# Weight slots that hold one part of the contraction of all experts of a pass, in the first two and the last two passes of a mixture-of-experts stage

## The diff under test

In the first two passes (`MIXED = 2`) a slot of the first weight holds, for every expert of the pass, one part of the contraction; in the last two (`MIXED_W2 = 11`) the same is done for the second weight. TensorE waits for one slot, multiplies what it holds for all the experts, and then waits for the next. A mixed slot comes in by one transfer for each expert, and a slot of the first weight is freed when its own matmuls have ended. The transposes of the combine weights move from before the first pass into it, and write four copies, one in each strip of 32 partitions; `b2` is loaded in four strips likewise, and its product is issued strip by strip.

```diff
+MIXED = 2
+MIXED_W2 = NPASS - 2
+def pieces(place):
+    t, part, _ = PLACES[place]
+    return LANES[SEQ[t]] if (t < MIXED if part < 2 else t >= MIXED_W2) else 1
+def arrivals(place):
+    return sum(16 * pieces(p) for p in range(place % MRING, place + 1, MRING))
+def w1_done(passes):
+    return passes + MIXED
...
-        b2 = at(M0 + 4096, D)
+        b2 = at(M0 + 4096, 2, P)
...
         def expert_freed(xp, place):
-            t, part, _ = PLACES[place]
-            return (xp.g1_mm[0], t + 1) if part == 0 else (xp.g1_mm[1], t + 1) if part == 1 else (xp.g2_mm, 2 * (t + 1))
+            t, part, i = PLACES[place]
+            if part == 2:
+                return xp.g2_mm, 2 * (t + 1)
+            return xp.g1_mm[part], 2 * t + 1 + i if t < MIXED else w1_done(t + 1)
...
+                    def load_piece(place, j, expert):
+                        _, part, i = PLACES[place]
+                        w = SLOT // pieces(place)
+                        src = expert[part].rearrange("o p n -> p (o n)")
+                        sp_.dma_start(expert_slot(place)[:, j * w:(j + 1) * w], src[:, i * w:(i + 1) * w]).then_inc(
                             xp.marr[place % MRING], 16)
...
-                    pe.wait_ge(*nth(cmb_v, 1, l))
-                    for g in range(G):
-                        last = mm(ps[0:N_EXP, 0, g * P:(g + 1) * P], cmb[:, g, :], ident, start=True, stop=True)
-                    last.then_inc(ct_mm, 1)
                     pe.wait_ge(*nth(ld_b1, 32, l))
-                    pe.wait_ge(*nth(ct_ev, 1, l))
                     biases()
+                    def combine_transposes():
+                        pe.wait_ge(*nth(cmb_v, 1, l))
+                        for g in range(G):
+                            for j in range(4):
+                                last = mm(ps[32 * j:32 * j + 32, 4, g * P:(g + 1) * P], cmb[:, g, :], ident,
+                                          start=True, stop=True)
+                        last.then_inc(ct_mm, 1)
...
+                        def mixed_weights(part, k):
+                            each = 4 // n
+                            slot = arrived_slot(place + part * n + k // each).rearrange(
+                                "p (i k n) -> p i k n", i=n, k=each)
+                            return [{k + j: slot[:, i, j, :] for j in range(each)} for i in range(n)]
...
                         for part in range(2):
-                            w = weights(part)
+                            if t >= MIXED:
+                                w = weights(part)
                             for k in range(4):
+                                if t < MIXED and k % 2 == 0:
+                                    w = mixed_weights(part, k)
...
+                                if t < MIXED and k == 1:
+                                    last.then_inc(xp.g1_mm[part], 1)
                             last.then_inc(xp.g1_mm[part], 1)
...
                         last.then_inc(xp.sct_mm, 1)
-                        w = weights(2)
+                        if first:
+                            combine_transposes()
+                        if t < MIXED_W2:
+                            w = weights(2)
                         pe.wait_ge(xp.at_ev, q + 1)
-                        for h in range(2):
-                            pe.wait_ge((xp.xt_a, xp.xt_v)[h], q + 2)
-                            for f in range(4):
...
+                        groups = [range(4)] if t < MIXED_W2 else [range(f, f + 4 // n) for f in range(0, 4, 4 // n)]
+                        for fs in groups:
+                            if t >= MIXED_W2:
+                                w = mixed_weights(2, fs[0])
+                            for h in range(2):
+                                if fs[0] == 0:
+                                    pe.wait_ge((xp.xt_a, xp.xt_v)[h], q + 2)
+                                for f in fs:
...
-                    pe.wait_ge(*nth(ld_b2, 16, l))
-                    for k in range(KC):
-                        mm(ps[:, 4 + k // 2, (k % 2) * NT:(k % 2 + 1) * NT], b2[0:N_EXP, k * P:(k + 1) * P],
-                           ctT[0:N_EXP, :], start=False, stop=True, skip_group_check=True)
+                    pe.wait_ge(*nth(ld_b2, 64, l))
+                    for c in range(2):
+                        for j in range(4):
+                            r = slice(32 * j, 32 * j + 32)
+                            mm(ps[:, 4 + j, c * NT:(c + 1) * NT], b2[r, c, :], ctT[r, :], start=False, stop=True,
+                               skip_group_check=True)
...
-                    act.wait_ge(*nth(ct_mm, 1, l))
-                    A(ctT[0:N_EXP, :], ps[0:N_EXP, 0, 0:NT], ACT.Copy).then_inc(ct_ev, 1)
...
                         A(SCT[:, :], ps[:, 1, 0:NT], ACT.Copy).then_inc(xp.sct_ev, 1)
+                        if first:
+                            act.wait_ge(*nth(ct_mm, 1, l))
+                            A(ctT[:, :], ps[:, 4, 0:NT], ACT.Copy).then_inc(ct_ev, 1)
```

More of the change, by code:

```diff
@@ L136 @@
 PER_LAYER = {
-    "ada_mm": 12, "ada_sb": 3, "ada_tr": 3, "b1_in": 32, "b2_in": 16, "cckv_ckr_in": 32, "cdk_in": 16,
+    "ada_mm": 12, "ada_sb": 3, "ada_tr": 3, "b1_in": 32, "b2_in": 64, "cckv_ckr_in": 32, "cdk_in": 16,
     "cdv_in": 16, "cmb_rdy": 1, "conv_rdy": 1, "ct_evac": 1, "ct_mm": 1, "dn_rdy": 4, "exl_rdy": 1,
@@ L435, in expert_parts, with load_part @@
                             exp_w2[bass.ds(b, 1), :, :]
-                    def load_part(place, src):
-                        sp_.dma_start(expert_slot(place), src.rearrange("o p n -> p (o n)")).then_inc(
-                            xp.marr[place % MRING], 16)
+                    def load_piece(place, j, expert):
[3 more added lines that the diff above has]
+                        sp_.dma_start(expert_slot(place)[:, j * w:(j + 1) * w], src[:, i * w:(i + 1) * w]).then_inc(
+                            xp.marr[place % MRING], 16)
+                    def load_part(place, experts):
+                        _, part, i = PLACES[place]
+                        if pieces(place) > 1:
+                            for j, expert in enumerate(experts):
+                                load_piece(place, j, expert)
+                        else:
+                            sp_.dma_start(expert_slot(place), experts[i][part].rearrange("o p n -> p (o n)")).then_inc(
+                                xp.marr[place % MRING], 16)
                     def held_part(place):
-                        t, part, i = PLACES[place]
-                        load_part(place, expert_parts(COL[t] + i)[part])
+                        t = PLACES[place][0]
+                        load_part(place, [expert_parts(COL[t] + i) for i in range(2)])
                     last_pos = [s + RING * later_uses(s) for s in range(RING)]
@@ L481, in load_pair @@
                                 sp_.wait_ge(s, v)
-                                load_part(start + j, (first, second)[j % 2][j // 2])
+                                load_part(start + j, (first, second))
                         with sp_.Else():
@@ L486, in load_pair @@
                                 sp_.wait_ge(s, v)
-                                if j % 2 == 0:
-                                    load_part(start + j, first[j // 2])
+                                if pieces(start + j) > 1:
+                                    load_piece(start + j, 0, first)
+                                    sp_.sem_inc(xp.marr[(start + j) % MRING], 16)
+                                elif j % 2 == 0:
+                                    load_part(start + j, (first,))
                                 else:
@@ L503, in _ @@
                                 sp_.wait_ge(*expert_freed(xp, place - MRING))
-                                load_part(place, parts[i][part])
+                                load_part(place, parts)
                                 place += 1
                     def freed(passes):
-                        return [(xp.g1_mm[0], passes)] * 2 + [(xp.g1_mm[1], passes)] * 2 + [(xp.g2_mm, passes * 2)] * 2
+                        return [(xp.g1_mm[0], w1_done(passes))] * 2 + [(xp.g1_mm[1], w1_done(passes))] * 2 + [
+                            (xp.g2_mm, passes * 2)] * 2
                     n_extra = sp_.value_load(meta[0:1, 0:1], min_val=0, max_val=MAX_LOOP)
@@ L861, in _, with arrived_slot @@
                     gather(range(KC))
-                    pe.wait_ge(*nth(cmb_v, 1, l))
-                    for g in range(G):
-                        last = mm(ps[0:N_EXP, 0, g * P:(g + 1) * P], cmb[:, g, :], ident, start=True, stop=True)
-                    last.then_inc(ct_mm, 1)
                     pe.wait_ge(*nth(ld_b1, 32, l))
-                    pe.wait_ge(*nth(ct_ev, 1, l))
                     biases()
+                    def combine_transposes():
[5 more added lines that the diff above has]
+                        last.then_inc(ct_mm, 1)
                     def expert_pass(t, place, n, q, first=False):
```

(55 more changed lines are left out.)

## The program it belongs to

```python
def _moe(h, p):                       # 256 tokens of 1024, 32 experts of width 512, top 4
    logits = (t @ p['router_w'] + p['router_b']).astype(jnp.float32)
    top_v, top_i = lax.top_k(logits, TOP_K)
    w_top = jax.nn.softmax(top_v, axis=-1)
    combine = jnp.einsum('tk,tke->te', w_top, jax.nn.one_hot(top_i, N_EXPERTS, dtype=jnp.float32))
    def expert(acc, e):
        w1, b1, w2, b2, ce = e
        gu = t @ w1 + b1
        gate = jnp.minimum(gu[:, :D_EXPERT], SWIGLU_LIMIT)
        up = jnp.clip(gu[:, D_EXPERT:], -SWIGLU_LIMIT, SWIGLU_LIMIT)
        act = (up + 1.0) * (gate * jax.nn.sigmoid(SWIGLU_ALPHA * gate))
        return acc + ce[:, None] * (act @ w2 + b2), None
    ...
```

## Where the time went without the edit

| | |
|---|---|
| time, median of 3 runs | 1664.01 us (1663.6 to 1665.43) |
| the profiled execution's own time | 1662.52 us |
| its span | 1660.7 us |
| TensorE matmul busy | 1521.6 us, 92% of the span |
| VectorE busy | 567.1 us, 34% |
| ScalarE busy | 258.9 us, 16% |
| moved by DMA | 545.73 MB, mean 329 GB/s |
| chain that ended last | TensorE 74%, DMA 17%, VectorE 6% |

### Profiler output for the unedited kernel

How to read it: one execution, slowest core, us unless ns; L and a number is a source line. 1 busy time by engine, 2 the same in 40 slices (tenths; PEclk the granted TensorE clock), 3 DMA queues, 4 the chain that set the end, 5 groups by cost and what they waited for, 6 DMA issues and landing times.

```text
span 1660.7 us, 19622 instructions
## 1 busy us (share of the span) xinstructions
PE 1521.6 (92%) x8000; PEld 892.1 (54%) x8000; DVE 567.1 (34%) x1457; ACT 258.9 (16%) x581; POOL 3.8 (0%) x6
## 2 busy tenths in 40 slices
PE   6999999989999989686899999999899999897869
PEld 2756788774454434242448567887643544343424
DVE  2368326334531112010134782363436211111112
ACT  2044122121000001000030441220300100000001
POOL 0000000000000000000000000000000000000000
PEclk8999999999999999897999999999999999999979
DMA  9753713877899999999996446229679999999995
GB/s 394 270 199 125 294 67 137 337 327 304 348 432 429 430 431 430 430 431 430 429 417 234 156 158 260 110 94 388 276 304 393 430 429 431 430 431 430 431 431 238
DMA packets 48697, 545.73 MB, mean 329 GB/s; under 512 B 12704, under 2 KB 13472, under 8 KB 15584
## 3 DMA queue, kind: packets, MB, share of 16 engines
q1 hardware_dynamic: 39488, 539.95, 77.7%
q10 hardware_dynamic: 9120, 4.53, 1.0%
HBM read 542.06 MB, written 2.40 MB: 328 GB/s over the span
## 4 chain that ended last, share of the span: by engine, by line
PE 74%; DMA 17%; DVE 6%; issue 1%; SPq 1%; ACT 0%; ACTq 0%; DVEq 0%
PE ps L701 18%; PE ps L888 14%; DMA ring<-exp_w_dram 13%; PE ps L908 10%; PE ps L662 7%; PE ps L849 4%; PE ps L916 4%; PE ps L668 3%; DMA arena<-exp_w_dram 2%; PE ps L572 2%; DMA ring<-front_dram 2%; PE ps L638 1%; PE ps L857 1%; PE ps L633 1%; PE ps L599 1%
## 5 line engine op out<-in xcount | busy, mean ns | idle before, releaser
L888 PE MATMUL ps<-ring,arena 128*32 128x512 f32 (+2 forms) x1216 | 293.6, 622 | 33.3 <-DMA arena<-exp_w_dram 24.4
L888 PE MATMUL ps<-arena 128*64 128x512 f32 (+1 forms) x896 | 237.0, 631 | 13.7 <-DMA ring<-exp_w_dram 13.7
L888 PEld LDWEIGHTS ps<-ring,arena 128*32 128x32 f32 (+2 forms) x1216 | 90.0, 131 | 190.6 <-issue 189.1
L701 PE MATMUL ps<-hT,ring 128*128 128x256 f32 x768 | 171.4, 379 | 0.0
L908 PE MATMUL ps<-ring,arena 128*32 128x512 f32 (+1 forms) x704 | 152.6, 640 | 13.7 <-DMA ring<-exp_w_dram 13.7
L701 PEld LDWEIGHTS ps<-hT,ring 128*128 128x128 f32 x768 | 144.1, 190 | 19.4 <-issue 1.0
L701 PE MATMUL ps<-arena,ring 128*128 128x256 f32 x640 | 144.6, 380 | 2.9 <-ACT arena L1104 1.6
L908 PE MATMUL ps<-arena 128*64 128x512 f32 (+2 forms) x352 | 106.1, 640 | 26.2 <-DMA ring<-exp_w_dram 26.2
L888 PEld LDWEIGHTS ps<-arena 128*64 128x64 f32 (+1 forms) x896 | 68.9, 131 | 113.2 <-issue 113.2
L701 PEld LDWEIGHTS ps<-arena,ring 128*128 128x128 f32 x640 | 118.8, 190 | 19.0 <-issue 2.7
L849 PE MATMUL ps<-arena,hT 128*128 128x128 f32 x896 | 116.6, 286 | 12.1 <-DVE arena L1605 12.1
(11 more groups left out here) (281 smaller groups left out, 1384.2 us busy)
## 6 DMA issues: line engine op xcount, KB each, us to landing
ring<-exp_w_dram SPq DMA_DIRECT2D x118, 2048.0 KB, 23.2
arena<-exp_w_dram SPq DMA_DIRECT2D x77, 2048.0 KB, 24.8
ring<-front_dram SPq DMA_DIRECT2D x58, 2048.0 KB, 10.2
ring<-front_dram SPq DMA_DIRECT2D x2, 1152.0 KB, 20.3
ring<-front_dram SPq DMA_DIRECT2D x2, 1024.0 KB, 21.5
ring<-front_dram SPq DMA_DIRECT2D x2, 640.0 KB, 28.6
xT<-x_in_dram SPq DMA_DIRECT2D x1, 1024.0 KB, 4.9
arena<-lru_gate_w_dram ACTq DMA_DIRECT2D x4, 256.0 KB, 18.8
```

Of the source, the lines that this page charges most:

```text
L701: last = mm(out, slot[:, k, cols], src[:, k, :], start=k == 0, stop=k == nk - 1)
L888: last = mm(ps[c, h, :], xTg[:, 4 * part + k, c], w[i][:, k, h * 512:(h + 1) * 512], start=False, stop=True, skip_group_check=True)
```

## On the chip

Run time went down by 0.7%.

The kernel takes 1652.96 us (median of four runs, 1649.64 to 1653.93) beside 1664.06 us before (1663.6 to 1665.43): a ratio of 0.993 with a 95% interval of 0.9918 to 0.9942, 11.1 us less. The profiled execution has a span of 1650.5 us, 10.2 us shorter.

A forecast was written before the change was run, and what follows sets the result against it. Transfers at 430 GB/s were taken to set the time between each layer's ends. Front 5.4 us plus tail 1.3 less 0.7 for packets, twice, gave 12 us, so 1652 us, range 1646 to 1659.

The forecast's parts named there:

- The overlap in strips: Front of each layer: the second bias, 4.41 us, overlaps to about 0.9 us over four row strips, 3.5 us saved.
- The clock: Front of each layer: so short a bias leaves the clock up; next first weight 13.88 instead of 16.26 us, 2.4 saved.
- The net gain of 5.4 us in each layer's front: Front of each layer: 3.5 and 2.4 us saved, less some 0.45 us for the added combine transposes.
- 0.45 us for the transposes of the combine weights: Front of each layer: the added transposes cost some 0.45 us between VectorE's work and the second weight.
- Slots freed half a part earlier let the transfers follow: Front of each layer: earlier freed slots let the transfers keep up with the time won; no separate size given.
- The tail: Last passes of each layer: splitting the second weight by contraction wins some 6 us, of which only 1.3 us survive.
- 0.7 us for smaller packets: Each layer: smaller packets cost little, taken as 0.7 us off the gain, judged by the small-packet queue.
- the bound that was forecast: Tail: the last pass's fourth slot lands near 1632.4 us; its second half starts at 1633.7, so only 1.3 us survive.
- The way to slower: Last pass's first weight: waits between four parts hold the clock at half, about 1673 us; chance of slower 0.04.

## Looking back

### Why the prediction came out

The kernel went from 1664.06 to 1652.96 us, and the main cause of these 11.1 us is the second bias at the front of each layer. It stood as sixteen pieces of 32 rows, one after another, 4.41 us; now they run in four strips of rows among the pieces of the first bias, and the clock stays up behind them. With the strips and the moved transposes alone the kernel took 1656.63 us, ratio 0.9955; with the mixed slots alone, which the change is named for, 1662.9 us, ratio 0.9989.

**The overlap in strips, forecast at 3.5 us a layer: right.** The scatter's end to the next first weight took 5.47 us before and 1.92 us after, 3.55 us less. The Trainium skill, in "TensorEngine Tiling (Array Packing)", section "Tiling Modes", says that tiles operate independently and can load weights and multiply in parallel; the trace agrees: sixteen pieces took about 1.1 us in four strips of 32 rows, where the same number over all 128 rows, one by one, took 3.65 us.

**The clock, forecast at 2.4 us a layer: right in size, by another reason than the one given.** Before, the granted clock stood at 0.50, the lower of the two levels (1.2 GHz), for 4.3 us behind the pieces of 32 rows, and the first weight took 16.26 us. With the strips it takes 13.88 us at 1.00 (2.4 GHz). With the sixteen pieces kept one after another but spread over 128 rows they took 3.65 us, the clock stayed at 1.00, and the first weight took 13.88 us as well. The forecast had the clock stay up because the stretch becomes short; in that run it was not short, and the clock stayed up all the same. What went with the fall was pieces of 32 rows that ran one after another.

**The net gain of 5.4 us in each layer's front: missed in one layer of two.** In the trace of the change the front (from the gather behind the first pass to the gather behind the third) was 3.73 us shorter in the first layer and 5.34 us in the second. The term that failed is the cost put against the gain: 0.45 us for the transposes of the combine weights, which move into the first pass. They took 0.57 us; but taking the wait for their copy away from the first pass also let TensorE finish that pass earlier, while VectorE, which prepares the gather's one-hot matrices, still set when it could start. TensorE then waited 2.17 us instead of 0.99, and in one layer of each of two traces of the changed kernel the gather behind that wait ran at a granted clock of 0.63, for 4.58 and 4.47 us instead of 2.94. With the transposes moved into that wait, 1.6 us of it were left, the gather took 2.94 us in both layers, and both fronts were 5.9 us shorter than before. That fits the longer wait as the cause and does not settle it: four of ten gathers behind a wait of 2.17 us took 2.94 us too, and the gather ahead of the first pass, behind 1.34 us of waiting in every kernel, took over 5 us instead of 3.84 in half of the cases. So the front gave 9.1 us in the trace where 10.8 were forecast.

**Slots freed half a part earlier let the transfers follow: true, and needless.** The strips without any mixed slot have the same fronts to 0.02 us, lose nothing of that gain behind them in the first layer and 1.1 us in the second, and took 1656.63 us against 1656.34 us with the first weight mixed as well. In the second layer the transfers did restart earlier, but in the kernel after they then stood short in two later stretches, of 16 us each, at 287 and 334 GB/s, until slots came free; before, they had one such stretch of 16 us at 199 GB/s.

**The tail, forecast at 1.3 us less 0.7 us for smaller packets in each layer: right in mechanism and near in size.** The second weight of the last but one pass ended 7 us earlier against the arriving transfers (its last part took 1.9 us where the whole took 9.03 us, in part at a granted clock of 0.50), and the next pass gave nearly all of it back: in the second layer it waited 3.15 us for its own first weight, and then took 16.93 us over it instead of 13.88, at a mean granted clock of 0.82; in the first it waited 3.04 us ahead of the first half of that weight and 1.24 us ahead of the second. With the mixed slots alone the second half of that weight started when a transfer ended, in both layers, which is the bound that was forecast. From the third pass to the last the layers became 0.36 and 0.51 us shorter. Against the strips with the first weight mixed, the mixed second weight gave 0.2 and 1.5 us in the traces, and the medians went from 1656.34 to 1652.96 us. The traces' spans differ as much, but 2.2 us of that lie ahead of the first layer's front, where the same kernel differed by 3.5 us between two traces. No run shows the 0.7 us taken off for smaller packets, and the queue whose line it was judged by does not carry the mixed slots. The runs show a small cost: in 32 us with transfers of 512 KB the rate was 423 GB/s where the whole stretch has 429, some 0.4 us, and the queue of the weights was busy for some 4 us more over both layers, known to 2 us, not all of it where the transfers set the time.

**The way to slower**, a clock held at half through the last pass's first weight, happened in part: it took 3.05 us more in the second layer. It came in time that was won from the wait, so it ate the gain and did not add to the end.

The sum was 12 us and the measured gain 11.1 us. It was reached with a front of 9.1 us instead of 10.8, a tail that gave 0.9 us instead of 1.2, and some 1 us between the trace's 10.2 us and the medians' 11.1 us that no step accounts for. Part of the nearness is luck: a slow gather costs about 1.5 us, and in which layer one ran slow differed between executions of the same kernel.

### What to carry to other kernels

Look for short products of few rows between long ones: what they cost is their own time and also the clock of what comes behind them, and spreading their pieces over strips of rows takes both away (3.5 and 2.4 us here, twice). Before a wait is split, ask what the next wait is: the split second weight ended 7 us earlier, and the transfers behind it left less than 1 us of that. Taking a wait off an engine that is not the one that sets the start of the next stage only lengthens its next wait, and for TensorE the longer wait may be paid for in clock, as six of ten gathers did here.

### What the runs showed of the hardware that was not expected

- Waits of TensorE that differ by a microsecond went with another clock behind them. In the traces of eight executions the gather behind the first pass followed a wait of 0.99 or 1.6 us six times, and took 2.94 us each time; it followed one of 2.17 us ten times, and took 4.3 to 4.6 us in six of them and 2.94 us in four. The same kernel had the slow gather in its first layer in one trace and in its second in another. The length of the wait is not all of it: the gather ahead of the first pass followed a wait of 1.34 us sixteen times, and took 3.84 us in eight and 5.3 to 5.5 us in the other eight. The Trainium skill, in "TensorE: Matmul & The Clock Gate", Part 1, says that the number of slow matmuls at a kernel's start varies from run to run; these traces agree, as 64 matmuls near the start of one kernel took 18.32 us in one and 21.14 us in another.
- SyncE can be held at a DMA issue itself. With the second weight's slots loaded by four transfers of 512 KB each, single issues in the chain took 4 us, where one takes 0.33 us when nothing holds it:

```profile
1564.62 4.07 SPq L462
...
1568.87 4.08 SPq L462
...
1582.26 0.33 SPq L462
```

The DMA engines stayed full meanwhile (share 1.00 from 1560 to 1592 us), so no transfer time was lost there.
